# Skip term of the state-space units on TensorE, and a changed order of loads and evictions at the start

### What is the reference?

```python
def ssd_chunked(x, dt, a, bmat, cmat):          # 16 heads of 64, state 128, chunks of 128 tokens
    a_cs = jnp.cumsum(ac, axis=2)
    seg = a_cs[:, :, :, None] - a_cs[:, :, None, :]
    L = jnp.exp(jnp.where(causal, seg, -jnp.inf))
    cb = jnp.einsum('bnlgk,bnsgk->bnlsg', cc, bc)
    y_diag = jnp.einsum('bnlsg,bnlsge,bnsgep->bnlgep', cb, L, xc)
    decay_states = jnp.exp(a_cs[:, :, -1:] - a_cs)
    states = jnp.einsum('bnlgk,bnlge,bnlgep->nbgepk', bc, decay_states, xc)
    chunk_decay = jnp.moveaxis(jnp.exp(a_cs[:, :, -1]), 1, 0)
    # prev <- chunk_decay * prev + states, from chunk to chunk
    y_off = jnp.einsum('bnlgk,nbgepk,bnlge->bnlgep', cc, prev, jnp.exp(a_cs))
    return (y_diag + y_off).reshape(b, s, H, p)
...
    y_ssd = ssd_chunked(xs, dt, a, bm, cm) + d_skip.astype(f32)[:, None] * xs      # the skip term
    y_ssd = y_ssd.reshape(b, s, SSD_INNER) * jax.nn.silu(z.astype(f32))
...
def reference(x, ...):
    h = x
    h = h + hybrid_mixer(rmsnorm(h, norm_mix_w), ...)      # retention heads and state-space heads
    h = h + squared_relu_mlp(rmsnorm(h, norm_mlp_w), w_up, w_down)
    return rmsnorm(h, norm_final_w)
```

### What does the change do?

The skip term leaves POOL: for each pair of heads, the block of x (as it lies before its transpose) is multiplied on TensorE by a diagonal matrix of `d_skip`, split in a bf16 high part `dgh` and a low part `dgl`, into the same PSUM group as the diagonal share. The two other POOL multiplications of the chunk (`xcd` and the state's decay) go to DVE. The selector matmul of `lstep` reads `asp` directly with one 128-column matmul for each head, so `spread` is no longer built; the selector table `SEL` is larger and is loaded later. At the start the eighth x block gets a buffer of its own (a second weight slot), the first two main x blocks are loaded after the next weight slab, and the evictions of the first head's values are ordered behind the squares of later x blocks.

```diff
-BEGIN = "w12w345w6w"
+BEGIN = "w12w345w6w7"
...
-    freeq.pop()
-    xst.append(at(slotpos[5], [2048], F32))
-    xst.append(xst[0])
+    xst += [at(slotpos[freeq.pop()], [2048], F32) for _ in range(2)]
...
     def norm_p(c):
-        act(xb[c % 2], xs_, AF.Square, scale=2048.0 ** -0.5, accum=ss)
+        squares.append(act(xb[c % 2], xs_, AF.Square, scale=2048.0 ** -0.5, accum=ss))
...
-        if c == 0:
-            last.append(load_x(7, xp, xs_, "pool"))
-            feed(1)
-        if c == 6:
-            freeq.append(5)
+        if c > 5:
+            freeq.append(11 - c)
+            last.append(len(P.recs))
             feed(1)
...
-        if c == 4 or c == 5:
-            load_x(c - 4, xm, xs_, "sp", last)
...
     def retP_v(h, pr):
         if h == 0:
             for c in (2 * pr, 2 * pr + 1):
-                v0_chunk(xnP, c, lambda src, c=c: act(vtok_p[0][:, c, :], src, AF.Copy, scale=kdcol(0, c)))
+                def behind(src, c=c):
+                    i = act(vtok_p[0][:, c, :], src, AF.Copy, scale=kdcol(0, c))
+                    P.recs[i]["deps"].add(squares[min(7, c + 1 + (c > 0))])
+
+                v0_chunk(xnP, c, behind)
...
     for c in range(8):
         norm_p(c)
+    for c in range(2):
+        load_x(c, xm, xbuf[c], "sp", last[:1])
...
             for q in range(2):
                 p = bank("L")
-                mm(p, SEL[:, g * 2 + q, :], spread[:, c].rearrange("p j t -> p (j t)"), True, True)
+                for hh in range(4):
+                    h = g * 8 + q * 4 + hh
+                    mm(p[:, hh * 128:(hh + 1) * 128], SEL[:, h, :], asp[:, c * 128:(c + 1) * 128], True, True)
...
-            tt(v3(xD), v3(xt[:, 0:512]), dskc[:, g * 8:(g + 1) * 8].unsqueeze(2).to_broadcast([128, 8, 64]), ALU.mult, "pool")
             tt(v3(t1), v3(pYo), bh(EA, c, g), ALU.mult)
-            tt(t1, t1, xD, ALU.add, "pool")
             pYd = bank("B")
             for t in range(4):
+                cs = slice(t * 128, (t + 1) * 128)
+                mm(pYd[:, cs], xsT[par][:, t, tsl], dgh[:, g * 4 + t, :], True, False)
+                mm(pYd[:, cs], xsT[par][:, t, tsl], dgl[:, g * 4 + t, :], False, False)
                 for hh in (2 * t, 2 * t + 1):
-                    mm(pYd[:, hh * 64:(hh + 1) * 64], M[:, hh, :], xt[:, hh * 64:(hh + 1) * 64], True, True)
+                    mm(pYd[:, hh * 64:(hh + 1) * 64], M[:, hh, :], xt[:, hh * 64:(hh + 1) * 64], False, hh == 2 * t + 1)
             tt(t1, t1, pYd, ALU.add)
             if c < 7:
-                tt(v3(xcd), v3(xt[:, 0:512]), bh(DTDS, c, g), ALU.mult, "pool")
+                tt(v3(xcd), v3(xt[:, 0:512]), bh(DTDS, c, g), ALU.mult)
                 pS = bank("B")
                 mm(pS, xt[:, 512:640], xcd, True, True)
                 Sg = Sst[:, g, :]
-                tt(v3(Sg), v3(Sg), bh(CD, c, g), ALU.mult, "pool")
+                tt(v3(Sg), v3(Sg), bh(CD, c, g), ALU.mult)
...
-          ([lambda: (dma("pool", SEL.rearrange("p h n -> p (h n)"), cstb[:, B_SEL:B_END]), dtM())], 0.9, 0.9), (prod(0), 0.9, 1.0))
-    dma("pool", spread[96:128].rearrange("p c j t -> p (c j t)"), cstb[96:128, B_ROW:B_SEL])
-    a3 = asp.rearrange("p (c t) -> p c t", c=8)
-    for j in range(4):
-        ts(spread[0:96, :, j, :], a3[0:96], hm[0:96, j:j + 1], None, ALU.mult)
+          ([dtM], 0.9, 0.9), (prod(0), 0.9, 1.0))
+    dma("pool", SEL.rearrange("p h n -> p (h n)"), cstb[:, B_SEL:B_END])
+    for k in range(8):
+        ts(dgh[:, k, :], ident, dskc[:, k:k + 1], None, ALU.mult)
+        stt(dgl[:, k, :], ident, dskc[:, k:k + 1], dgh[:, k, :], ALU.mult, ALU.subtract)
```

More of the change, by code:

```diff
@@ L18 @@
 XW = 1024
-ARENA = 212736
+ARENA = 212480
 NSLOT = 6
@@ L35 @@
 C_NW, C_NMW, C_MIXW, C_CW, C_CB, C_DTB, C_ALOG, C_DSK = 0, 16, 32, 48, 96, 108, 124, 140
-C_KDP, C_KD, C_EPSR, C_FLAG, C_EPS, C_ID, C_SMALL = 156, 188, 192, 196, 197, 204, 332
-C_HM, C_DMASK, C_TRI, C_STRI, C_ONES, C_END = 200, 332, 844, 972, 1100, 1228
-B_ROW, B_SEL, B_END = 0, 4096, 4096 + 512
+C_KDP, C_KD, C_EPSR, C_FLAG, C_EPS, C_ID, C_SMALL = 148, 180, 184, 188, 189, 192, 320
+C_DMASK, C_TRI, C_STRI, C_ONES, C_END = 320, 832, 960, 1088, 1216
+B_ROW, B_SEL, B_END = 0, 1024, 1024 + 2048
 class V:
@@ L539, in act @@
             c += 190.0
-        P.op("act", lambda e: e.activation(out=R(out), in_=R(in_), func=func, **kw), ins, outs, c, lat=0.0, table=table)
+        return P.op("act", lambda e: e.activation(out=R(out), in_=R(in_), func=func, **kw), ins, outs, c, lat=0.0, table=table)
     def dcost(out, two, eng="dve"):
@@ L578, in build_program @@
     pos_s = off[0]
-    spread = alloc([8, 4, 128], BF16)
+    SEL = alloc([16, 128], BF16)
     kv2 = at(pos_s, [2, 8, 256], BF16)
-    SEL = alloc([4, 128], BF16)
+    dgh = alloc([8, 128], BF16)
+    dgl = alloc([8, 128], BF16)
     SM = alloc([8, 8, 16], F32)
-    xD = alloc([512], F32)
+    asp = alloc([1024], BF16)
+    Sst = alloc([2, 512], F32)
     raw = alloc([12, 2, 3], F32)
@@ L586, in build_program @@
     htmp = alloc([12, 3], F32)
-    Sst = alloc([2, 512], F32)
     Sstb = alloc([2, 512], BF16)
@@ L605, in build_program @@
     cw = cv(C_CW, 48).rearrange("p (j c) -> p j c", j=4)
-    cb, dtb, abc, dskc = cv(C_CB, 12), cv(C_DTB, 16), cv(C_ALOG, 16), cv(C_DSK, 16)
-    hm = cv(C_HM, 4)
+    cb, dtb, abc, dskc = cv(C_CB, 12), cv(C_DTB, 16), cv(C_ALOG, 16), cv(C_DSK, 8)
     kdp, kd, epsr, flag, epsc = cv(C_KDP, 32), cv(C_KD, 4), cv(C_EPSR, 4), cv(C_FLAG, 1), cv(C_EPS, 1)
@@ L734, in transpose16 @@
                wv[:, half * 8:half * 8 + 8].unsqueeze(2).to_broadcast([128, 8, 128]), ALU.mult)
-    last = []
+    last, squares = [], []
     def norm_p(c):
@@ L950, in build_program @@
     group0[4]()
+    dma("pool", asp[96:128, :], cstb[96:128, B_ROW:B_ROW + 1024])
     dtP()
@@ L984, in build_program @@
     mid = alloc([1024], BF16)
-    spot(pos_x + 8192)
-    asp = alloc([1024], BF16)
     spot(pos_t)
@@ L1453, in _consts @@
     blk, tok = np.arange(16), np.arange(1024) % 128
-    cstb[96:112, B_ROW:B_SEL] = np.tile(np.where(tok[None, :] // 8 < blk[:, None], -30000.0, 0.0), (1, 4))
-    cstb[96:112, B_SEL:B_END] = np.tile(np.arange(128)[None, :] // 8 == blk[:, None], (1, 4))
+    cstb[96:112, B_ROW:B_ROW + 1024] = np.where(tok[None, :] // 8 < blk[:, None], -30000.0, 0.0)
+    cstb[96:112, B_SEL:B_SEL + 2048] = np.tile(np.arange(128)[None, :] // 8 == blk[:, None], (1, 16))
     for h in range(16):
         for r in range(3):
-            cstb[32 * r + h, B_SEL + h // 4 * 128:B_SEL + (h // 4 + 1) * 128] = 1.0
-            cst[32 * r + h, C_HM + h % 4] = 1.0
+            cstb[32 * r + h, B_SEL + h * 128:B_SEL + (h + 1) * 128] = 1.0
     return rope_p, rope_m, cst, cstb
@@ L1507 @@
             (C_MIXW, np.concatenate([rows(ret_norm_w), rows(ssd_norm_w)], 1)), (C_CW, cwp), (C_CB, rows(conv_b)),
-            (C_DTB, bc(dt_bias)), (C_ALOG, bc(a_log)), (C_DSK, bc(d_skip))]
+            (C_DTB, bc(dt_bias)), (C_ALOG, bc(a_log)), (C_DSK, np.repeat(f(d_skip), 64).reshape(8, 128).T)]
     in_maps = []
```

### Where does the old version spend its time?

The page is one execution under the profiler, slowest core; times in us unless marked ns, Lnnn a source line. Parts: engine busy times, 40 slices in busy tenths (PEclk is TensorE's granted clock), DMA queues, the critical chain, the costliest instruction groups (busy, mean ns, idle before and its releaser), DMA issues.

```text
span 1691.2 us, 25498 instructions; the slowest of 8 cores (1687.4 to 1691.2 us)
## 1 busy us (share of the span) xinstructions
PE 1644.6 (97%) x9562; PEld 889.5 (53%) x9562; DVE 710.0 (42%) x1328; ACT 398.3 (24%) x763; POOL 189.2 (11%) x357
## 2 busy tenths in 40 slices
PE   4999999999899999999999999999999999999997
PEld 3887775444467667445444444444444444444443
DVE  4587667777765555547212111221112112111235
ACT  4543224667532222012110001110011100011013
POOL 1121113555400000000000000000000000000000
PEclk9999999999999999999999999999999999999999
DMA  9876424424184154662743545443544443544423
GB/s 229 204 160 126 90 47 73 76 51 74 26 176 73 33 96 79 172 100 39 126 79 57 81 70 100 75 75 51 100 75 75 75 75 63 96 78 79 84 68 157
DMA packets 23002, 154.78 MB, mean 92 GB/s; under 512 B 2560, under 2 KB 2816, under 8 KB 5568
## 3 DMA queue, kind: packets, MB, share of 16 engines
q0 software_dynamic: 17552, 124.66, 41.9%
q1 hardware_dynamic: 5328, 28.48, 4.9%
HBM read 260.54 MB, written 8.39 MB: 159 GB/s over the span
## 4 chain that ended last, share of the span: by engine, by line
PE 93%; DVE 2%; issue 2%; ACT 1%; DMA 1%; POOL 0%; DVEq 0%; ACTq 0%; POOLq 0%
PE psum L519 91%; PE psum L522 2%; DVE arena L549 1%; DMA arena<-w_v 1%; ACT arena L540 1%; DVE arena L558 1%; POOL arena L549 0%; DVE arena L553 0%; ACT L540 0%; DVEq L378 0%; DVEq L397 0%; POOL arena L553 0%; DVE arena L562 0%; ACTq L397 0%; POOLq L397 0%
## 5 line engine op out<-in xcount | busy, mean ns | idle before, releaser
L519 PE MATMUL psum<-arena 128*128 128x512 bf16 (+3 forms) x8826 | 1613.5, 344 | 15.8 <-DVE arena L549 6.5
L519 PEld LDWEIGHTS psum<-arena 128*128 128x128 bf16 x8826 | 844.9, 98 | 760.6 <-issue 28.7
L549 DVE TENSOR_TENSOR arena<-arena 128x512 bf16<-128x512 f32 (+6 forms) x341 | 164.7, 489 | 383.6 <-ACT arena L540 373.7
L540 ACT ACTIVATE arena<-psum 128x512 f32<-128x512 f32 (+4 forms) x234 | 130.6, 567 | 792.4 <-PE psum L519 771.0
L549 DVE TENSOR_TENSOR arena<-arena,psum 128x512 f32<-128x512 f32 x190 | 129.9, 686 | 375.2 <-PE psum L519 366.9
L540 ACT ACTIVATE arena<-arena 128x512 bf16<-128x512 f32 (+3 forms) x207 | 151.7, 744 | 377.6 <-DVE arena L549 200.2
L549 DVE TENSOR_TENSOR arena<-psum,arena 128x512 f32<-128x512 f32 (+5 forms) x251 | 176.4, 728 | 116.0 <-PE psum L519 93.6
L558 DVE SCALAR_TENSOR_TENSOR arena<-psum,arena 128x511 f32<-128x511 f32 (+2 forms) x164 | 111.5, 693 | 41.0 <-ACT arena L540 34.8
L540 ACT ACTIVATE arena<-psum,arena 128x128 f32<-128x128 f32 (+3 forms) x212 | 90.4, 540 | 101.2 <-PE psum L519 68.1
L549 POOL TENSOR_TENSOR arena<-arena 128x1 f32<-128x1 f32 (+4 forms) x128 | 88.8, 701 | 80.9 <-ACT arena L540 44.4
L558 DVE SCALAR_TENSOR_TENSOR arena<-arena 128x2 f32<-128x2 f32 (+3 forms) x191 | 70.6, 375 | 16.9 <-ACT arena L540 2.1
(11 more groups left out here) (20 smaller groups left out, 38.0 us busy)
## 6 DMA issues: line engine op xcount, KB each, us to landing
arena<-w_up POOLq DMA_DIRECT2D x32, 1024.0 KB, 10.9
arena<-w_down POOLq DMA_DIRECT2D x32, 1024.0 KB, 9.1
arena<-w_ret POOLq DMA_DIRECT2D x22, 1024.0 KB, 10.8
arena<-xm SPq DMA_DIRECT2D x16, 1024.0 KB, 10.3
arena<-w_xs POOLq DMA_DIRECT2D x8, 1024.0 KB, 13.1
arena<-w_out POOLq DMA_DIRECT2D x8, 1024.0 KB, 10.2
arena<-xp POOLq DMA_DIRECT2D x7, 1024.0 KB, 26.4
y<-arena SPq DMA_DIRECT2D x14, 512.0 KB, 2.7
```

The costliest lines, as they stand in the source:

```text
L519: P.op("pe", lambda e: e.matmul(R(out), lhsT=lhsT, rhs=rhs, start=start, stop=stop), [lhsT, rhs], [out], c, lat=163.0)
L540: P.op("act", lambda e: e.activation(out=R(out), in_=R(in_), func=func, **kw), ins, outs, c, lat=0.0, table=table)
L549: P.op(eng, lambda e: e.tensor_tensor(out=R(out), in0=R(a), in1=R(b), op=op), [a, b], [out], dcost(out, True, eng), lat=0.0)
```

### How fast was the old version?

| what | value |
|---|---|
| time, median of 3 runs | 1692.57 us (1691.65 to 1693.94) |
| the profiled execution: its own time | 1692.72 us |
| span of its slowest core (core 6) | 1691.2 us; all cores 1687.4 to 1691.2 us |
| TensorE (PE) busy | 1644.6 us, 97% |
| VectorE (DVE) busy | 710.0 us, 42% |
| ScalarE (ACT) busy | 398.3 us, 24% |
| GpSimd (POOL) busy | 189.2 us, 11% |
| PE in the chain that ended last | 93% |
| 300 to 350 us: PE, DVE, ACT, POOL busy | 45.54, 38.58, 33.18, 26.73 us |
| 350 to 400 us: PE, DVE, ACT, POOL busy | 47.70, 37.26, 36.49, 26.91 us |
| 0 to 25 us: PE busy | 5.65 us |

### What was expected?

TensorE was taken to bound the kernel, in the scan too: 1692.6 + 7.5 (added matmul work) - 8.5 (scan waits and gaps) - 1 (head) = 1690.6 us; predicted 1690.5 us, range 1683 to 1699.

### Did it help?

About level: a run takes 0.28% less time than it did.

The kernel with the change took 1689.06 us (median of 10 runs) beside 1694.01 us for the kernel before in the same session; the ratio is 0.9972, 95% interval 0.9961 to 0.9982, so it is 3 to 6.6 us faster, 4.7 us by the middle.

A forecast was written before the change was run, and what follows sets the result against it.

The forecast's parts named there:

- The 128 added matmuls cost 7.1 us, paid in full: Scan, TensorE: eight 128-column skip-term matmuls for each of 16 chunk units, 56 ns each, add 7.1 us.
- The other 0.4 us of added work: Scan, TensorE: splitting 32 wide selector matmuls into four each adds an estimated 0.4 us.
- Waits and gaps in the scan shrink by 8.5 us: Scan, TensorE: the 13.2 us of waits shrink by about half, 7 us, short gaps between matmuls by 1.5 us.
- DVE takes about 19 us more: Scan, DVE: scaled x and state decay move there at about 0.68 us each, some 19 us more.
- the strongest way to the other side: Scan: DVE releases banks last, waits stay at 13 us, added matmuls paid in full: 1700 us; chance of slower 0.26.
- The change can win at most the waits: Scan, 290 to 500 us: at most TensorE's matmul waits, about 13.2 us, can be won; new matmuls count against them.
- The start gains 1 us, and the later loads of weights and main x have slack: Head: earlier squares recover about 1 us of 5.8 us of waits; later next-weight and main x loads have slack.

### Why was the prediction right, and where a step of it was off?

The kernel became 0.28% faster (1689.06 us measured, 1690.5 us predicted). The gain was larger than forecast, 4.7 us against about 2 us. The main cause is the one that was named: TensorE waited less in the state-space scan, because POOL's arithmetic left it. From 290 to 500 us TensorE's idle time fell from 12.7 to 3.2 us. Two runs show it. With the order of loads and evictions at the start put back as it was and only the scan changed, the time was 0.9970 of the kernel before (0.9956 to 0.9983), against 0.9972 for the whole change. And with 86 us of multiplications that nobody reads put on POOL beside the changed scan, it was 0.9997 (0.9987 to 1.0007): no gain.

Point by point:

- *The 128 added matmuls cost 7.1 us, paid in full.* Right. Left out, they gave 5.8 us of time (about 3 us either way), and the waits grew by 1.5 us. The price of 56 ns for a 128-column matmul came from transposes in the trace and held. The other 0.4 us of added work, for splitting the selector matmuls, was not measured by itself. (The Trainium skill, page "TensorE: Matmul & The Clock Gate", section "Wait — 56ns, not 53.3ns?", gives 55.6 ns for this size back to back; the trace agrees, with 16 in 0.89 us.)
- *Waits and gaps in the scan shrink by 8.5 us.* Right in size: 9.5 us of idle time went. The mechanism was only half of it. The prediction spoke of POOL's steps being long and standing in the chain of each chunk. The run with POOL work that nobody waits for shows that 3.8 of the 9.5 us return without any such chain, and there POOL's work made DVE's two-input products slower (1219 ns back to 1392 ns for the widest). What brought the other 5.7 us is not shown; no single POOL step carries it: with only the state update back on POOL the idle time was 5.0 us, with only the skip term 7.0 us.
- *DVE takes about 19 us more.* Off. 28 operations of about 0.68 us were added, but DVE's busy time in the stretch hardly moved (154.3 to 155.8 us on the two slowest cores), since its other operations became faster once POOL was quiet: the wide products by about 5.6 us in all, the operations of 2 or 3 columns by about 12 us. So the strongest way to the other side, DVE as the new last engine with the waits at 13 us, did not come; in the run with POOL kept busy, DVE was busy 169.8 us and the waits were 7.0 us.
- *The change can win at most the waits.* Too narrow: it left out the clock. Before, TensorE on six of eight cores was granted 0.98 or 0.99 of full speed in the scan; after, all had 1.00, which is worth 2 to 4 us on those cores.
- *The start gains 1 us, and the later loads of weights and main x have slack.* This is the step that failed. The typical core won 2.4 us there (TensorE idle of the first 100 us from 23.2 to 20.8 us), but the later loads have no slack. The main x is asked for only when the next weight slab has landed, at 68.6 us on the slowest core; DMA was nearly idle there from 66.0 to 71.5 us and then saturated from 75 to 100 us (share 1.01; 0.77 in the kernel before), and TensorE stood idle for 3.2 us until the main x landed and was normed. The time is that of the slowest core, so no gain of the new start shows in it. Asking for the main x earlier, beside the slab, did not cure it: the ratio was 0.9979 (0.9968 to 0.9989), and the slab came late instead.

The account of the typical (median) core: waits in the scan -9.5 us, the first 100 us -2.4 us, the clock about -3 us on most cores (an estimate from 0.98 and 0.99 over 210 us), the added work +7 us; together about -8 us, against -8.0 us measured for the median core. The slowest core gave back 3 to 4 us of that at the start, which leaves the measured 4.7 us. That the forecast time came within 1.5 us is therefore partly luck: the clock's gain and the loss at the start, both unforeseen, have opposite signs.

What stays open: where the 5.7 us of waits come from that POOL work nobody reads does not bring back. The two POOL steps put back one at a time do not add up to them, and putting both back beside the new selector matmuls was not tried, so the new selector matmuls remain a rival for a part of it. Why the clock dips went is not shown either. Whether the skip term belongs on TensorE at all is also open: with it left on POOL and only the state update moved, the ratio was 0.9960 (0.9946 to 0.9974), not told apart from the change's 0.9972, and 2.5 us faster than the other half alone in the same session.

### What carries over to other kernels?

An engine that looks like a free place for spare work can be paid for by its neighbour: before moving work to or from POOL, compare the mean duration of DVE's same-shaped operations in stretches where POOL is busy and where it is quiet. Price the move on the engine that bounds the kernel (here 7 us of matmuls) against the waits of that stretch, and try each half of the move by itself, since here either half alone gave about the whole gain (0.9974 and 0.9960 against 0.9972). And where the metric is the slowest of many cores, a start that is ahead on the median can be worth nothing: look at the slowest core, and there at whether DMA is saturated or stands idle because a load is asked for late.

### What did the runs show of the hardware that was not expected?

DVE's slowing beside POOL depends on where DVE's operands lie. In the kernel before, and with multiplications that nobody reads put on POOL, products of two SBUF inputs took 1392 to 1460 ns (1,024 wide) and 779 to 791 ns (512 wide); with POOL quiet 1219 and 685 ns. A two-column operation took 255 to 259 ns against 157 ns. The 512-wide operations that read PSUM took 679 to 688 ns in either case. It depends on what runs at the same moment: with only the state update on POOL (49 us of 210) the 1,024-wide product kept 1216 ns, while a 512-wide one took 782 ns. The Trainium skill (page "SBUF — State Buffer", section "SBUF: two separate sides") says that GpSimd and DVE contend for one pair of SBUF ports, held for a whole instruction, and that a DVE operation with two SBUF inputs is among those that need it, against a GpSimd operation that reads SBUF; the traces agree for the two-input products, by the durations above.

The granted clock can fall in the middle of a dense kernel. These are slices of 10 us of the kernel before on core 6 (from and to, length, then busy us of PE, PEld, DVE, ACT and POOL with instructions, granted clock, DMA share, GB/s):

```profile
370.00:380.00 10.00, 8.48 (x45) 3.54 (x44) 4.72 (x13) 7.27 (x26) 2.79 (x12) 0.83 0.39 123
...
450.00:460.00 10.00, 6.29 (x55) 4.30 (x53) 9.06 (x10) 6.32 (x11) 8.86 (x8) 1.00 0.09 13
460.00:470.00 10.00, 9.72 (x50) 4.64 (x51) 5.94 (x16) 2.78 (x6) 1.56 (x2) 0.83 1.03 192
```

In the slice ahead of the second dip PE had been busy 6.29 of 10 us; then the mean granted clock was 0.83 (part of the slice at the lower of the two levels, 1.2 GHz), which costs up to 1.7 us each time. On core 1 of the same execution PE was busy 6.10 us in the same slice and the clock stayed at 1.00 from 290 to 500 us, so such a dip also differs from core to core. The two cores without a dip there had the shortest spans of the kernel before, by 2 to 4 us.
